# Mixture-of-experts rows weighted at the gate products and added in DRAM by the scatters, in a one-core decoder-layer kernel

**Profile.** The page is one execution under the profiler, slowest core; times in us unless marked ns, Lnnn a source line. Parts: engine busy times, 40 slices in busy tenths (PEclk is TensorE's granted clock), DMA queues, the critical chain, the costliest instruction groups (busy, mean ns, idle before and its releaser), DMA issues.

```text
span 760.6 us, 11134 instructions
## 1 busy us (share of the span) xinstructions
PE 707.4 (93%) x4071; PEld 347.6 (46%) x4071; DVE 397.7 (52%) x1107; ACT 213.4 (28%) x502; POOL 194.5 (26%) x208
## 2 busy tenths in 40 slices
PE   9999999999999999899999958999999999978575
PEld 6555555557666655455555542233222322222131
DVE  0677767775668664676555561333332333211267
ACT  3566655521551644311111210110111011100123
POOL 1011112010212424021111233655444544401111
PEclk9999999999999999999999957999999999989878
DMA  8911130040110013985221759899999999999897
GB/s 306 358 37 59 41 112 16 0 174 1 63 63 0 1 54 96 383 298 200 83 84 55 301 191 381 327 375 352 364 380 426 426 423 424 426 426 421 331 382 285
DMA packets 36136, 173.56 MB, mean 228 GB/s; under 512 B 6962, under 2 KB 13566, under 8 KB 26330
## 3 DMA queue, kind: packets, MB, share of 16 engines
q1 hardware_dynamic: 27650, 154.27, 51.7%
q0 software_dynamic: 8000, 17.24, 6.1%
q10 hardware_dynamic: 432, 1.34, 0.4%
HBM read 154.27 MB, written 25.78 MB: 237 GB/s over the span
## 4 chain that ended last, share of the span: by engine, by line
PE 65%; DVE 13%; DMA 9%; ACT 5%; issue 3%; SPq 3%; POOL 1%; DVEq 0%; POOLq 0%; ACTq 0%
PE PS L2204 17%; PE PS L2220 9%; PE PS L2023 6%; PE PS L2015 6%; PE PS L2001 4%; DMA RD<-in_wexp 4%; PE PS L1851 4%; PE PS L1982 3%; PE PS L1852 2%; PE PS L1971 2%; DVE RD L1239 2%; DMA BIG<-ypair 2%; PE PS L1835 2%; PE PS L2063 2%; DMA cst<-in_cst 1%
## 5 line engine op out<-in xcount | busy, mean ns | idle before, releaser
L2204 PE MATMUL PS<-BIG,RD 128*32 128x512 f32 x1184 | 157.2, 624 | 11.6 <-issue 8.3
L895 POOL DMA_INDIRECT RD<-xtab,rot x84 | 85.0, 1012 | 39.2 <-issue 24.7
L2204 PEld LDWEIGHTS PS<-BIG,RD 128*32 128x32 f32 x1184 | 42.8, 114 | 100.9 <-issue 100.8
L2220 PE MATMUL PS<-BIG,RD 128*32 128x512 f32 x536 | 75.9, 592 | 0.7 <-ACT RD L1176 0.7
L1851 PE MATMUL PS<-BIG 128*128 128x512 f32 x128 | 66.0, 597 | 0.0
L1703 DVE SCALAR_TENSOR_TENSOR RD<-RD,PS 128x256 f32<-128x256 f32 x22 | 9.1, 415 | 105.6 <-ACT RD L1159 105.6
L792 POOL TENSOR_TENSOR stat<-stat,mhalf 128x1 f32<-128x1 f32 (+1 forms) x27 | 15.5, 575 | 187.3 <-DVE stat L1229 85.1
L1725 DVE STREAM_TRANSPOSE RD<-RD 128x1024 f32<-128x1024 f32 x21 | 43.4, 2064 | 31.8 <-DMA RD<-xtab,rot 31.8
L2023 PE MATMUL PS<-BIG 128*128 128x512 f32 x128 | 59.5, 609 | 0.3 <-DVE xin L1502 0.3
L2015 PE MATMUL PS<-BIG 128*128 128x512 f32 x128 | 58.2, 599 | 0.0
L2001 PE MATMUL PS<-BIG 128*128 128x344 f32 x192 | 57.3, 454 | 0.0
(11 more groups left out here) (327 smaller groups left out, 1098.2 us busy)
## 6 DMA issues: line engine op xcount, KB each, us to landing
BIG<-in_wexp SPq DMA_DIRECT2D x26, 2048.0 KB, 10.4
BIG<-in_wexp SPq DMA_DIRECT2D x26, 1024.0 KB, 15.9
RD<-in_wexp SPq DMA_DIRECT2D x4, 2048.0 KB, 18.1
BIG<-ypair SPq DMA_DIRECT2D x8, 1024.0 KB, 8.9
xin<-in_x SPq DMA_DIRECT2D x13, 512.0 KB, 3.7
BIG<-in_wxy SPq DMA_DIRECT2D x4, 1024.0 KB, 4.7
xin<-in_wexp SPq DMA_DIRECT2D x4, 1024.0 KB, 15.2
out_y<-RD SPq DMA_DIRECT2D x8, 512.0 KB, 4.0
```

Of the source, the lines that this page charges most:

```text
L895: pool.indirect_dma_start(xg[:, p3, j * CHUNK_D:(j + 1) * CHUNK_D], None, xtab.rearrange("t (q e) -> (t q) e", q=NQ), bass.IndirectOffsetO ...
L2204: o = MM(PS[own, 2 + p2, :], xgT[:, p2, at:at + STRIP], wgu[place_of(n, j) % NG][:, k * 512:(k + 1) * 512], start=(k == 0), stop=(k == KD ...
L2220: o = MM(PS[own, 5 + half, :], hT[:, p2, k, own], wdn[place_of(n, j) % ND][k][:, at:at + 512], start=(k == 0), stop=(k == KF - 1))
```

**Starting point.**

| | before |
|---|---|
| time, median of 3 runs | 759.53 us (757.8 to 761.6) |
| the profiled execution's own time | 762.54 us |
| its span in the profile | 760.6 us |
| TensorE matmul busy | 707.4 us, 93% |
| VectorE / ScalarE / GpSimd busy | 397.7 / 213.4 / 194.5 us |
| DRAM read / written | 154.27 / 25.78 MB |
| last `ypair` scatter, issued | 716.3 us |
| first tail load, issued | 722.1 us |

**Task.**

```python
def hier_moe(x, w_rg, b_rg, w_re, b_re, wg, wu, wd):
    ...                                    # top-1 group of 4, top-2 of its 8 experts
    comb = one_hot(group) * (pg_sel * top_2_weights)      # two weights a token
    for g in range(N_GROUPS):
        hg = jnp.einsum('td,edf->tef', x, wg[g])          # d 1024, f 256
        hu = jnp.einsum('td,edf->tef', x, wu[g])
        hh = jax.nn.silu(hg) * hu * comb[:, g, :, None]
        y = y + jnp.einsum('tef,efd->td', hh, wd[g])
    return y
...
x = x + hier_moe(rmsnorm(x, ln2_g), ...)
y_prompt = rmsnorm(x, final_g)
```

**Change tried.** The DRAM table `x2d` is gone. Row 0 of each token's pair in `ypair` is filled with `x2` by the stores that filled `x2d`, row 1 is filled with zeros by nine new stores (4.2 MB in all) early in the kernel, and the scatters add to what the rows hold. The weights go to a small DRAM table `wtab` once the router is done, and each round fetches its 128 of them, one 4-byte word a row, with an indirect gather on GpSimd; VectorE multiplies by them where it multiplied by 0.5. In the tail, the reads of `x2`, the 18 diagonal matrices, one of three matmuls a tile and one of two VectorE operations a tile are gone.

```diff
-    x2d = nc.dram_tensor("x2d", (TOKENS, D_MODEL), F32).ap()
+    wtab = nc.dram_tensor("wtab", (TOPK * TOKENS, 1), F32).ap()
+    pairs = ypair.rearrange("(t two) d -> t two d", two=TOPK)
...
+            for t in range(NT):
+                sp.dma_start(pairs[t * P:t * P + rows, 1, :].rearrange("p (c w) -> p c w", w=P),
+                             kT_all[0:rows, 0:P].rearrange("p (o w) -> p o w", o=1).to_broadcast([rows, KD, P]))\
+                    .then_inc(zero_out, 16)
...
-                sp.dma_start(x2d[t * P:t * P + rows, :], xr[i % NX][0:rows]).then_inc(x2_out[i % NX], 16)
+                sp.dma_start(pairs[t * P:t * P + rows, 0, :], xr[i % NX][0:rows]).then_inc(x2_out[i % NX], 16)
...
-            sp.dma_start(x2_all[:, 1:NPT, :], x2d[P:SEQ, :].rearrange("(t p) d -> p t d", p=P)).then_inc(x2_in, 16)
-            sp.dma_start(x2_all[0:NDEC, NPT, :], x2d[SEQ:TOKENS, :]).then_inc(x2_in, 16)
             sp.wait_ge(gu_ps, last_round(NE - 5) + 1)
-            sp.dma_start(x2s[0], x2d[0:P, :]).then_inc(x2_in, 16)
...
+            def gather_w(n):
+                alone(pool)
+                pool.indirect_dma_start(wsl[:, n:n + 1], None, wtab, bass.IndirectOffsetOnAxis(pids_all[:, n:n + 1].bitcast(U32), 0),
+                                        bounds_check=TOPK * TOKENS - 1, oob_is_err=False).then_inc(w_in, 16)
...
                 pool.indirect_dma_start(ypair, bass.IndirectOffsetOnAxis(pids_all[:, n:n + 1].bitcast(U32), 0),
                                         yo[:, n % 2, :], None,
-                                        bounds_check=TOPK * TOKENS - 1, oob_is_err=False).then_inc(yo_out[n % 2], 16)
+                                        bounds_check=TOPK * TOKENS - 1, oob_is_err=False, compute_op=ALU.add)\
+                    .then_inc(yo_out[n % 2], 16)
...
-                V.scalar_tensor_tensor(hh[:, p2, :], hh[:, p2, :], 0.5, PS[:, 2 + p2, D_EXPERT:2 * D_EXPERT], ALU.mult,
+                dve.wait_ge(w_in, 16 * n + 16 + W_IN)
+                V.scalar_tensor_tensor(hh[:, p2, :], hh[:, p2, :], wsl[:, at:at + 1], PS[:, 2 + p2, D_EXPERT:2 * D_EXPERT], ALU.mult,
                                        ALU.mult).then_inc(h_ok, 1)
...
-                V.scalar_tensor_tensor(x2, yp[t][:, HALF:D_MODEL], comb[:, t, 0:1], x2, ALU.mult, ALU.add).then_inc(dve_done, dq.up())
-                dve.wait_ge(dve_done, dq.now())
-                V.scalar_tensor_tensor(x2, yp[t][:, D_MODEL + HALF:], comb[:, t, 1:2], x2, ALU.mult, ALU.add).then_inc(x3_ok, 1)
+                V.tensor_tensor(y[:, HALF:D_MODEL], y[:, HALF:D_MODEL], y[:, D_MODEL + HALF:], ALU.add).then_inc(x3_ok, 1)
...
-                MM(out, ident[0:rows, 0:rows], x2s[t][0:rows, 0:HALF], start=True, stop=False)
-                MM(out, dgc[0:rows, t, 0, 0:rows], yp[t][0:rows, 0:HALF], start=False, stop=False)
-                MM(out, dgc[0:rows, t, 1, 0:rows], yp[t][0:rows, D_MODEL:D_MODEL + HALF], start=False, stop=True).then_inc(x3p_ps, 1)
+                MM(out, ident[0:rows, 0:rows], yp[t][0:rows, 0:HALF], start=True, stop=False)
+                MM(out, ident[0:rows, 0:rows], yp[t][0:rows, D_MODEL:D_MODEL + HALF], start=False, stop=True).then_inc(x3p_ps, 1)
```

More of the change, by code:

```diff
@@ L223, in build @@
         wdn += [[cst[:, K_MASK:K_MASK + D_MODEL], dnx[:, :]]]
-        x2s = [big[:, n_e + GUW:n_e + GUW + D_MODEL]] + [x2_all[:, t, :] for t in range(1, NT)]
         RE = Region(big[:, 0:n_e])
@@ L302, in build @@
         yp = [yp4[:, t, :] if t < 4 else yp5[:, t - 4, :] for t in range(NT)]
-        RC.phase()
-        dgc = RC.cut(NT, TOPK, P)
         RD.phase()
@@ L315, in build @@
         pids_all = RO.cut(NU).bitcast(I32)
+        wsl = RO.cut(NU + 1)
         key = RO.cut(NE)[0:NE]
@@ L481, in build @@
         X2_OUT = 16
-        x2_in = cst_in
-        X2_IN = 16
+        wtab_out = cst_in
+        WTAB_OUT = 16
+        zero_out = par_in
+        ZERO_OUT = 16 * 8
+        w_ok = inn_ok
+        W_OK = NFT
         wxy_in = [sem("wxy_in0"), sem("wxy_in1")]
@@ L486, in build @@
         scat = [sem("scat0"), sem("scat1")]
+        w_in = scat[1]
+        W_IN = 2 * 16 * (NT // 2)
         gu_in = [sem("gu_in%d" % i) for i in range(4)] + x_in + [vnew_in]
@@ L617, in _ @@
             sp.dma_start(Vs[0:1, :, :], vnew.rearrange("(o b) d -> o b d", o=1)).then_inc(vnew_in, 16)
+            sp.wait_ge(mem0, 7)
+            for t in range(NT):
+                rows = P if t < NPT else NDEC
+                sp.dma_start(pairs[t * P:t * P + rows, 1, :].rearrange("p (c w) -> p c w", w=P),
+                             kT_all[0:rows, 0:P].rearrange("p (o w) -> p o w", o=1).to_broadcast([rows, KD, P]))\
+                    .then_inc(zero_out, 16)
             sp.wait_ge(qkv_ps, NT)
@@ L651, in _ @@
             sp.wait_ge(kwin_out, 64)
+            sp.wait_ge(zero_out, 16 * NT + ZERO_OUT)
             load_gu(0)
@@ L740, in load_more @@
                 sp.dma_start(dn_whole[F_D], a["wexp"][ds(e, 1), :, GUW:].rearrange("o p n -> (o p) n")).then_inc(dn_in[F_D], 16)
-            sp.wait_ge(gu_ps, last_round(NE - 6) + 1)
-            sp.dma_start(x2_all[:, 1:NPT, :], x2d[P:SEQ, :].rearrange("(t p) d -> p t d", p=P)).then_inc(x2_in, 16)
-            sp.dma_start(x2_all[0:NDEC, NPT, :], x2d[SEQ:TOKENS, :]).then_inc(x2_in, 16)
             sp.wait_ge(gu_ps, last_round(NE - 5) + 1)
-            sp.dma_start(x2s[0], x2d[0:P, :]).then_inc(x2_in, 16)
             sp.dma_start(gfb, a["gf"].partition_broadcast(P)).then_inc(gf_in, 16)
@@ L902, in gather_rows @@
                 nc.gpsimd.tensor_copy(pidg[:, 0, :], lists[:, ds(col, 1), 0]).then_inc(pidg_ok, 1)
-                pool.wait_ge(pidg_ok, v + 1)
+                nc.gpsimd.tensor_copy(pidg[:, 1, :], lists[:, ds(col, 1), 1]).then_inc(pidg_ok, 1)
+                pool.wait_ge(pidg_ok, 2 * v + 2)
                 alone(pool)
@@ L907, in gather_rows, with gather_w_more @@
                                         bounds_check=TOKENS - 1, oob_is_err=False).then_inc(xg_in[0], 16)
+            def gather_w(n):
+                alone(pool)
+                pool.indirect_dma_start(wsl[:, n:n + 1], None, wtab, bass.IndirectOffsetOnAxis(pids_all[:, n:n + 1].bitcast(U32), 0),
+                                        bounds_check=TOPK * TOKENS - 1, oob_is_err=False).then_inc(w_in, 16)
+            def gather_w_more():
+                alone(pool)
+                pool.indirect_dma_start(wsl[:, NU:NU + 1], None, wtab, bass.IndirectOffsetOnAxis(pidg[:, 1, :].bitcast(U32), 0),
+                                        bounds_check=TOPK * TOKENS - 1, oob_is_err=False).then_inc(w_in, 16)
             def spread_round(n):
@@ L928, in spread @@
                                         yo[:, p2, :], None,
-                                        bounds_check=TOPK * TOKENS - 1, oob_is_err=False).then_inc(yo_out[p2], 16)
+                                        bounds_check=TOPK * TOKENS - 1, oob_is_err=False, compute_op=ALU.add)\
+                    .then_inc(yo_out[p2], 16)
             alone(pool)
@@ L938, in _ @@
             scatter(NT - 1)
+            pool.wait_ge(scat[1], W_IN)
+            pool.wait_ge(pid_ok, 3)
+            pool.wait_ge(wtab_out, 32 + WTAB_OUT)
+            gather_w(0)
             pool.wait_ge(gu_ps, 2)
             gather(3)
[L941 to L945, removed]
+            pool.wait_ge(w_in, 16 + W_IN)
+            gather_w(1)
+            for i in range(NX):
+                pool.wait_ge(x2_out[i], 16 * (NT // NX) + X2_OUT)
+            pool.wait_ge(zero_out, 16 * NT + ZERO_OUT)
+            for n in range(NU):
+                if 1 <= n < NU - 4:
                     gather(n + 4)
+                if n + 2 < NU:
+                    pool.wait_ge(w_in, 16 * (n + 2) + W_IN)
+                    gather_w(n + 2)
                 spread_round(n)
+                if n == 0:
+                    gather(4)
             pool.wait_ge(lists_in, 16)
@@ L951, in _ @@
             with pool.If(nv > 0):
+                pool.wait_ge(vtab_ok, 2)
                 col = pool.value_load(vtab[0:1, MAXV:MAXV + 1], min_val=0, max_val=NCOL - 1)
@@ L954, in _ @@
                 gather_rows(0, col)
+                pool.wait_ge(w_in, 16 * NU + W_IN)
+                gather_w_more()
+                pool.wait_ge(w_in, 16 * (NU + 1) + W_IN)
                 with pool.Fori(0, nv) as v:
@@ L960, in _ @@
                     spread(further(v), v, col)
+                    pool.wait_ge(w_in, 16 * v + 16 * (NU + 1) + W_IN)
+                    gather_w_more()
                     pool.wait_ge(yo_out[0], 16 * v + 16 * (NU // 2 + 1))
                     pool.wait_ge(xg_in[0], 16 * v + 16 * (XG0 + 2))
+                    pool.wait_ge(w_in, 16 * v + 16 * (NU + 2) + W_IN)
                 pool.wait_ge(vtab_ok, 1)
@@ L1152, in _ @@
             last = TURN[NT - 1]
-            act.dma_start(x2d[last * P:(last + 1) * P, :], xr[(NT - 1) % NX]).then_inc(x2_out[(NT - 1) % NX], 16)
```

(44 more changed lines are left out.)

**Effect.**

| | before | after |
|---|---|---|
| median | 761.12 us (10 runs) | 793.08 us (788.45 to 795.26, 10 runs) |
| ratio | | 1.04, 95% interval 1.0361 to 1.044 |
| span of the profiled execution | 760.6 us | 791.7 us |
| last weight load landed | 702.7 us | 736.4 us (701.19 + 35.19) |
| first tail load issued | 722.1 us | 755.9 us |

A forecast was written before the change was run, and what follows sets the result against it. The prediction took the DMA engines as the limit of the expert rounds, up to the last weight load landing at 702.7 us. It summed 18 + 3 - 3 + 2 = +20 us, less 2 us, to 778 us, range 757 to 792.

The forecast's parts named there:

- The limit: In the expert rounds the DMA engines bound the kernel, at a share of 1.01 and 424 to 425 GB/s from 590 to 690 us.
- The adds: Scatters before the last weights land also read old rows, some 7.7 MB at 425 GB/s: +18 us.
- The room of 2 us in the rounds before 590 us: Expert rounds before 590 us may absorb some of the added DMA load: -2 us.
- The fetches: In the expert rounds, 2064 weight fetches of 4 bytes add perhaps 3 us.
- The tail: After the last scatter, only the two tiles at either end and the shorter start count: -3 us.
- The last scatter: The final scatter before the tail, 5.44 us in the chain, takes perhaps 2 us longer.
- The removed x2 reads: 4.2 MB of x2 reads, issued at 684.66 us behind the last weight loads, give back 0 before 702.7 us.
- the case that the adds are free: Rival: adding scatters hold the engines no longer than plain ones, the 18 us vanish, near 754 us; faster overall got 0.14.

**Why the prediction was right in direction and in one of the two causes, and low by 15 us.**

The kernel took 793.08 us; 778 was predicted, with a range up to 792, so the time came out 1 us above it. The kernel became 32 us slower for two reasons of about equal size: the adding scatters make the DMA engines, which are the limit, read the old rows too (18 us), and the first two fetches of weights arrive late and leave those engines idle for 15 us (16 us at the end). With both taken out it took 759.12 us; with the adds alone 777.49, with the fetches alone 775.11. So the sum is 759 + 18 + 16 = 793 us. The rest of the change saves 2 us against the 761.12 us of before, and 4 us against the 763.12 us that the kernel before took on the chip of these further runs.

**The limit.** The prediction took the DMA engines as the limit of the expert rounds. Right: they were full at a share of 1.01 to 1.02 from 590 to 690 us, and both the further bytes and the idle time came out at the end.

**The adds, predicted +18 us before the last weights land and +2 us at the last scatter, less 2 us for room in earlier rounds.** Right, and this is one half of the outcome. With scatters that overwrite, the changed kernel took 775.11 us, 18.0 us less; with the weight fetches out as well, the add still cost 18.4 us (777.49 against 759.12). The traces divide it nearly as forecast: the last weights landed 16.4 us later with the adds (736.4 against 720.0 us; 13.2 us where there are no fetches), and the last scatter took 2.1 us longer (5.77 against 3.65). The estimate was 7.7 MB of old rows at 425 GB/s. The rate in the full stage shows them: 393 GB/s with the adds, 422 without, at an equal share of 1.01 to 1.02. The Trainium skill, "DMA: Bandwidth & Descriptors", section "Rules for kernel authors", says that an accumulate "reads its destination and writes it later"; the measured 18 us agree with that reading. That the size fits so well is in part luck. The adds held the engines 24 us for all 22 scatters, so some 22 us for the 20 of this term and not 18 (an estimate, 24 x 20/22), and more of it than the 2 us allowed for did not reach the end.

**The room of 2 us in the rounds before 590 us.** It was there. In the kernel before, the DMA share was 0.96 and 0.97 from 520 to 560 us. With no fetch in the way, the shares of the four stretches of 20 us from 480 to 560 us were 0.97, 1.00, 0.99 and 0.95 without the adds and 0.98, 1.01, 1.02 and 1.01 with them, about 2 us of the engines' time.

**The fetches, predicted +3 us.** This is the step that failed: the prediction said that "2064 fetches of 4 bytes add perhaps 3 us more", and so priced them by traffic. They cost 16 us, the other half of the outcome: with no fetch the kernel took 777.49 us against 793.08. By traffic they cost about 1 us, as a run with all fetches but an earlier place for the first two shows (778.41 us, 0.9 us over no fetch at all, which is within the spread of the runs). The rest is a wait. A fetch whose 4 bytes a row are used in the same round was put on GpSimd behind other waits, and VectorE needs it before TensorE can go on. TensorE then frees no weight buffer, and the DMA engines, the limit, lost 15 us between 480 and 520 us. What was lost there was not made up, since their share was 0.98 to 1.02 from then to the last weight load. The trace of before showed what was needed to see it (start us, us; line 1706 is round 0's product on VectorE, 895 a row gather and 859 a list scatter, both issued by GpSimd, POOL in the rows):

```profile
466.13 1.00 POOL L895 DMA_INDIRECT RD<-xtab,rot  x1 [8.58 <-DMA RD<-xtab,rot]
467.66 0.42 DVE L1706 SCALAR_TENSOR_TENSOR RD<-RD,PS 128x256 f32<-128x256 f32 x1
472.71 0.98 POOL L859 DMA_INDIRECT rowlist<-payload,idxs  x1 [0.30 <-issue]
```

The product ran at 467.66 us, and GpSimd waited for round 1's rows until 466.13 and then issued until 473.69. A fetch behind that could only come late.

**The tail, predicted -3 us.** From the first tail load to the end it went from 38.5 to 35.8 us in the changed kernel, -2.7 us. In the four further kernels that ran, with the same tail, it was 36.5 to 38.2 us, so -0.3 to -2.7 is the safer reading. One matmul and one VectorE operation a tile less gives little. The prediction's reason is that the 12.7 MB of loads and stores there stay, 30 us at 425 GB/s; no run tests it. It is not all of the tail: in the kernel before the end came 38.5 us after the first tail load was issued, and the DMA share from 725 to 760 us was 0.88 (0.90 from 760 to 792 us in the changed kernel).

**The last scatter, predicted +2 us.** From its issue to the first tail load it took 6.0 us, before 5.8, so only +0.2 us is seen. Behind it stand two changes that cancel. The add makes this scatter 2.1 to 2.6 us longer (5.77 us against 3.65 with overwriting; without fetches 5.69 against 3.09), as forecast. The `x2` reads, which no longer stand ahead of it, had made it 2.4 us longer (5.44 us in the kernel before, 3.09 with neither adds nor fetches).

**The removed x2 reads, predicted 0.** Right for the time up to the last weights: in the run with neither fetches nor adds they landed at 705.3 us (before 702.7), so nothing came back ahead of them, although 4.2 MB fewer were read. Behind them the 2.4 us at the last scatter came back, which the prediction named only for the case that the adds are free.

**What to carry to other kernels.**

Price a small new transfer by who waits for it and by what stands ahead of it in the issuing engine's order, not by its bytes; above all at the start of a stage whose limit is a stream that is fed by freed buffers, where each us of idleness of that stream comes out at the end. Trace the first two rounds of such a loop by hand, since the steady rounds can hide a late transfer and the first cannot. An add in DRAM moves arithmetic into the DMA engines: where these are the limit, count the old rows as bytes to be moved.

**What the runs showed of the hardware that had not been expected.**

The profile's GB/s, its bytes by queue and its DRAM read total do not count the old rows that an adding scatter reads. With adds the read total was 150.06 MB, and without them it was 150.06 MB too. Of these views only the engines' share tells them: 8.9% against 6.0% of 16 engines for the software queue. That is 24 us for 8.45 MB, where plain bytes at 424 GB/s would take 20 us, so the old rows held the engines about 1.2 times as long as plain bytes would.

An adding scatter also takes GpSimd longer to issue, as the lines of the operation show (duration in ns, min, median, max). With adds, in the changed kernel:

```profile
L935 POOL DMA_INDIRECT ypair<-RD,rot x22: 1573/1618/1905, 500.5 to 749.9; - x22
```

and with overwriting:

```profile
L935 POOL DMA_INDIRECT ypair<-RD,rot x22: 997/1034/1187, 497.2 to 733.6; - x22
```

It is 1618 ns against 1034 ns. No run shows what this costs by itself; GpSimd was busy for 28.35 of 50 us from 590 to 640 us, so it had room there.

A fetch of 512 bytes in all took 2.64 us from issue to landing when the engines had room (at 477.59 us in the changed kernel), 5.39 us at 492.85 us, and up to 12.74 us (at 624.43 us) once they were full, longer than the 10.8 us of a round in the kernel before. The Trainium skill, "DMA: Bandwidth & Descriptors", section "Latency and other measured facts", gives a DMA a fixed cost of about 2 us. The first fetch is near that, and the loaded ones are far above it, so in a full stage the measured time has to be used.
